# Summing the eight output tiles of a projection: adds on VectorE and three ones-matmuls behind the last tile, against eight ones-matmuls between the tiles

### What does this kernel compute?

```python
def _rmsnorm(x, g):
    y = x * lax.rsqrt(jnp.mean(x * x, axis=-1, keepdims=True) + EPS)
    return y * g
...
# first block: layer 0 (even0, ffn0), layer 1 (odd0, ffn1)
x = x + concat(mla, retention) @ w_out_even      # even0
x = x + conv_ffn(rmsnorm(x))                     # ffn0, ffn1
x = x + gla @ w_out_odd                          # odd0
# second block: layer 0 (even1), layer 1 (odd1)
h = layer_norm(DN_ALPHA * h + mix @ w_out, ...)  # even1, odd1
h = layer_norm(DN_ALPHA * h + hier_moe(h), ...)
```

### What does the change do?

The adds on VectorE are gone. Each tile, or its square, is multiplied by the matrix of ones by itself: after tile t, TensorE issues the sum of tile t-1, and the sum of tile 7 stands behind the last tile. In odd0 (`together=2`) the sums start after tile 2, with tiles 0 and 1. The squares go to two buffers in turn, each free again when the sum two tiles back is done. `dve_out` now calls `dve_ahead`, so that at the first tile of a chunk the scale of the next chunk is made ahead of the eviction instead of behind it. The hunks left out below only drop the last argument of the calls of `dve_out`.

```diff
--- before.py
+++ after.py
@@ -494,78 +494,53 @@
 OUT_BANKS = (4, 5, 6, 7)
 
 
-ADDED = 6
-
-
-def sums_at(k, then):
-
-    if then == "rms":
-        return [k.t(36)] + [k.t(37 if t % 2 else 39) for t in range(1, KT)]
-    return [k.t(38)] + k.x[1:]
-
-
-def pe_out(k, e, w, stage, name, act, then, free, tile=pe_tile):
+def pe_out(k, e, w, stage, name, act, then, free, tile=pe_tile, together=0):
+
 
     v, a, p = k.s(f"dve_{stage}"), k.s(f"act_{stage}"), k.s(f"pe_{stage}")
+
+    def total(i):
+        if then == "rms":
+            w.wait_ge(*a.past("square", i))
+            src = k.t(36 + i % 2)
+        else:
+            w.wait_ge(*v.past("out", i))
+            src = k.x[i]
+        e.matmul(k.PB[3][:, :], k.cst("ones"), src, start=i == 0, stop=i == KT - 1).then_inc(*p.up("total", i))
+
     for t in range(8):
         if t >= 4:
             w.wait_ge(*v.past("out", t - 4))
         else:
             free(OUT_BANKS[t])
         tile(k, e, w, name, t, act, k.PB[OUT_BANKS[t % 4]][:, :], t == 0)
+        if t >= max(together, 1) and then in ("rms", "mean"):
+            for i in range(0 if t == together else t - 1, t):
+                total(i)
     if then in ("rms", "mean"):
-        src = sums_at(k, then)
-        for t in (0, 6, 7):
-            if t == 0:
-                w.wait_ge(*v.past("added", ADDED - 1))
-            else:
-                w.wait_ge(*(a.past("square", t) if then == "rms" else v.past("out", t)))
-            e.matmul(k.PB[3][:, :], k.cst("ones"), src[t], start=t == 0, stop=t == 7).then_inc(*p.up("total", t))
+        total(7)
 
 
 def act_out(k, e, w, stage, name, then):
-    v, a = k.s(f"dve_{stage}"), k.s(f"act_{stage}")
+    v, a, p = k.s(f"dve_{stage}"), k.s(f"act_{stage}"), k.s(f"pe_{stage}")
     for t in range(8):
         act_ahead(k, e, w, name, t)
         if then == "rms":
             w.wait_ge(*v.past("out", t))
-            if t >= 3:
-                w.wait_ge(*v.past("added", t - 2))
-            e.activation(sums_at(k, then)[t], k.x[t], ACT.Square).then_inc(*a.up("square", t))
+            if t >= 2:
+                w.wait_ge(*p.past("total", t - 2))
+            e.activation(k.t(36 + t % 2), k.x[t], ACT.Square).then_inc(*a.up("square", t))
         elif then == "sum":
             w.wait_ge(*v.past("out", t))
             act_square_sum(k, e, w, t, k.x[t], stage, "xsum", t)
 
 
-def dve_added(k, e, w, stage, then, t):
-
-    v, a = k.s(f"dve_{stage}"), k.s(f"act_{stage}")
-    i = t - 1
-    if then in ("rms", "mean") and 1 <= i < ADDED:
-        src = sums_at(k, then)
-        if then == "rms":
-            w.wait_ge(*a.past("square", i))
-        else:
-            w.wait_ge(*v.past("out", i))
-        if i > 1:
-            w.wait_ge(*v.past("added", i - 1))
-        first = k.x[0] if then == "mean" and i == 1 else src[0]
-        e.tensor_tensor(src[0], first, src[i], ADD).then_inc(*v.up("added", i))
-
-
-def dve_out(k, e, w, stage, name, act, then):
+def dve_out(k, e, w, stage, name, act):
     v = k.s(f"dve_{stage}")
     for t in range(8):
-        i, q = place(name, t)
-        if q == 0:
-            dve_tile_scale(k, e, w, name, t, act)
-        if q == 1:
-            dve_lo(k, e, w, i + 1)
+        dve_ahead(k, e, w, name, t, act)
         sc = act_evac(k, e, w, name, t)
         e.scalar_tensor_tensor(k.x[t], k.PB[OUT_BANKS[t % 4]][:, :], sc, k.x[t], MUL, ADD).then_inc(*v.up("out", t))
-        if q == 0:
-            dve_scale(k, e, w, i + 1)
-        dve_added(k, e, w, stage, then, t)
 
 
 def act_log_sigmoid(k, e, w, sig, z, t1, *event):
...
@@ -1777,7 +1752,6 @@
         w.wait_ge(*k.s("pe_tile").past(m.down, t))
         w.wait_ge(*v.past("early", t))
         e.scalar_tensor_tensor(out, k.PB[LATE_BANKS[t % 2]][:, :], late, out, MUL, ADD).then_inc(*v.up("out", t))
-        dve_added(k, e, w, m.stage, m.then, t)
 
 
 def odd0_at(k):
@@ -2015,7 +1989,7 @@
         else:
             pe_tile(k, e, w, name, t, act, bank, False)
 
-    pe_out(k, e, w, "odd0", "w_out_odd", m.parts, "rms", free, tile)
+    pe_out(k, e, w, "odd0", "w_out_odd", m.parts, "rms", free, tile, 2)
 
 
 def odd0_act(k, e, w):
...
```

More of the change, by code:

```diff
@@ L1349, in even0_dve @@
     dve_parts(k, e, w, "even0", "mix", H, k.as_hi, k.as_lo)
-    dve_out(k, e, w, "even0", "w_out_even", k.given_parts("even0", "mix"), "rms")
+    dve_out(k, e, w, "even0", "w_out_even", k.given_parts("even0", "mix"))
 def even0_pool(k, e, w):
@@ L2235, in odd0_dve @@
         head_lo(i)
-    dve_out(k, e, w, "odd0", "w_out_odd", m.parts, "rms")
+    dve_out(k, e, w, "odd0", "w_out_odd", m.parts)
 def odd0_pool(k, e, w):
@@ L2952, in even1_dve @@
     w.wait_ge(*a.past("grow", 7))
-    dve_out(k, e, w, "even1", "w_out_even_2", m.parts, "mean")
+    dve_out(k, e, w, "even1", "w_out_even_2", m.parts)
     dve_layernorm(k, e, w, 0)
@@ L3783, in odd1_dve @@
     w.wait_ge(*a.past("grow", 7))
-    dve_out(k, e, w, "odd1", "w_out_odd_2", k.given_parts("odd1", "mix"), "mean")
+    dve_out(k, e, w, "odd1", "w_out_odd_2", k.given_parts("odd1", "mix"))
     dve_layernorm(k, e, w, 1)
```

### Where does the old version spend its time?

How to read it: one execution, slowest core, us unless ns; L and a number is a source line. 1 busy time by engine, 2 the same in 40 slices (tenths; PEclk the granted TensorE clock), 3 DMA queues, 4 the chain that set the end, 5 groups by cost and what they waited for, 6 DMA issues and landing times.

```text
span 2480.4 us, 29019 instructions
## 1 busy us (share of the span) xinstructions
PE 2269.9 (92%) x11286; PEld 1047.4 (42%) x11286; DVE 1273.3 (51%) x2489; ACT 1221.3 (49%) x2102; POOL 238.2 (10%) x323
## 2 busy tenths in 40 slices
PE   6989999999899999899999899969996999879984
PEld 2334653444343444344444446533333444343332
DVE  5456655445545556777654584652115736552213
ACT  6534555666547666566665664531115664331112
POOL 0000000000000420000000000112221002111231
PEclk9999999999999999999999999979997999779997
DMA  5220002222232210222223131439973220328996
GB/s 191 85 96 9 1 34 79 108 101 78 81 108 85 103 68 35 93 98 98 81 94 115 73 99 52 188 140 376 401 285 142 102 102 1 154 101 317 393 413 235
DMA packets 68105, 335.86 MB, mean 135 GB/s; under 512 B 12104, under 2 KB 12392, under 8 KB 53760
## 3 DMA queue, kind: packets, MB, share of 16 engines
q1 hardware_dynamic: 50800, 266.11, 28.2%
q0 software_dynamic: 17168, 67.90, 7.2%
HBM read 370.64 MB, written 23.07 MB: 159 GB/s over the span
## 4 chain that ended last, share of the span: by engine, by line
PE 78%; DVE 10%; ACT 6%; issue 3%; DMA 2%; POOL 0%; DVEq 0%; SPq 0%; POOLq 0%; ACTq 0%
PE PB L375 11%; PE PB L376 11%; PE PB L377 11%; PE PB L3166 9%; PE PB L3190 4%; PE PB L1642 3%; PE PB L1643 3%; PE PB L1644 3%; PE PB L394 2%; PE PB L395 2%; PE PB L396 2%; DVE WS L313 2%; ACT junk L254 1%; PE PB L3153 1%; DMA T<-moe_x,small 1%
## 5 line engine op out<-in xcount | busy, mean ns | idle before, releaser
L375 PE MATMUL PB<-AS,WS 128*128 128x512 f16 x1416 | 544.5, 385 | 41.0 <-DVE AS L445 16.4
L376 PE MATMUL PB<-AS,WS 128*128 128x512 f16 x1416 | 544.0, 384 | 0.0
L377 PE MATMUL PB<-AS,WS 128*128 128x512 f16 x1416 | 543.4, 384 | 0.0
L313 DVE SCALAR_TENSOR_TENSOR WS<-raw,sc,WS 128x1024 f16<-128x1024 f32 (+3 forms) x288 | 324.7, 1188 | 92.4 <-ACT WS L300 92.4
L300 ACT ACTIVATE WS<-raw,sc 128x1024 f16<-128x1024 f32 (+3 forms) x288 | 284.3, 1056 | 63.9 <-DVE sc L280 63.9
L254 ACT ACTIVATE junk<-raw 128x1024 f16<-128x1024 f32 (+3 forms) x288 | 280.5, 974 | 9.0 <-ACT junk L423 0.4
L3166 PE MATMUL PB<-T 128*64 128x512 f32 x768 | 234.6, 614 | 14.9 <-issue 12.2
L375 PEld LDWEIGHTS PB<-AS,WS 128*128 128x128 f16 x1416 | 139.5, 99 | 232.9 <-issue 26.7
L377 PEld LDWEIGHTS PB<-AS,WS 128*128 128x128 f16 x1416 | 140.1, 99 | 172.1 <-issue 8.8
L376 PEld LDWEIGHTS PB<-AS,WS 128*128 128x128 f16 x1416 | 139.6, 99 | 165.9 <-issue 8.0
L3251 ACT ACTIVATE T<-PB 128x256 f32<-128x256 f32 x32 | 12.3, 383 | 290.8 <-PE PB L3166 290.8
(11 more groups left out here) (612 smaller groups left out, 3440.8 us busy)
## 6 DMA issues: line engine op xcount, KB each, us to landing
T<-in_moe_up SPq DMA_DIRECT2D x26, 2048.0 KB
raw<-in_w_up SPq DMA_DIRECT2D x22, 2048.0 KB, 7.8
T<-in_moe_down SPq DMA_DIRECT2D x26, 1024.0 KB
raw<-in_w_down SPq DMA_DIRECT2D x16, 1408.0 KB, 5.9
raw<-in_w_in_even SPq DMA_DIRECT2D x8, 2048.0 KB, 7.9
raw<-in_w_in_odd SPq DMA_DIRECT2D x8, 2048.0 KB, 7.8
moe_y<-X SPq DMA_DIRECT2D x32, 512.0 KB
WS<-in_moe_up SPq DMA_DIRECT2D x6, 2048.0 KB
```

Of the source, the lines that this page charges most:

```text
L313: e.scalar_tensor_tensor(lo[q], raw[q], s, hi[q], MUL, SUB).then_inc(*k.s("dve_split").up("lo", i, q))
L375: e.matmul(bank, wh[:, q, c, :], act.hi[c], start=c == 0, stop=False)
L376: e.matmul(bank, wh[:, q, c, :], act.lo[c], start=False, stop=False)
L377: m = e.matmul(bank, wl[:, q, c, :], act.hi[c], start=False, stop=c == kt - 1)
```

### What were the times without the change?

| | |
|---|---|
| median time | 2479.75 us |
| profiled execution | 2482.16 us, span 2480.4 us, mean granted TensorE clock 0.955 |
| TensorE (PE) busy | 2269.9 us, 92% of the span |
| VectorE (DVE) busy | 1273.3 us, 51% |
| ScalarE (ACT) busy | 1221.3 us, 49% |
| chain that ended last | PE 78%, DVE 10%, ACT 6%, issue 3%, DMA 2% |
| L523, the ones-matmuls | 30 instructions (two for each of 15), 592 ns each |
| L553, the adds on VectorE | 25, 682 ns each |
| L534, the squares | 24, 630 ns each |

### What was expected?

TensorE was taken to bound the five output projections: 3 x 5.2 + 2 x 4.4 + 4.2 = 28.6 us more, of which two or so may be absorbed elsewhere. Predicted 2507.5 us, range 2501 to 2512.

### Faster or slower?

The edit cost 1.1% of the run time.

The changed kernel takes 2507.66 us (median of 4 runs, 2506.54 to 2509.45) beside 2480.95 us for the kernel before on the same chip: 26.7 us more, ratio 1.0106 with a 95% interval of 1.0087 to 1.0126. Its profiled execution has a span of 2501.2 us, mean granted clock 0.959, and itself took 2503.01 us.

A forecast was written before the change was run, and what follows sets the result against it.

The forecast's parts named there:

- The price of a sum: Output projections: each sum costs 0.86 us of TensorE, six inside each loop, 5.2 us per projection.
- The tails: Behind the last tile: RMS projections get nothing back; each of two mean projections gets 0.8 us, leaving 4.4.
- The adds that went away: VectorE: 25 adds of 0.68 us go, off the path, so they bring nothing.
- the rival by which the adds had been holding back weight splits: Removed adds (17 us) had delayed splits TensorE awaits; added matmuls fill idle time; end near 2475 us; chance of faster 0.02.
- The wait in odd0: odd0, before the sum of tile 1: TensorE waits some 4.2 us for square 1, delayed behind eviction 1.
- the sum of the prediction: All five output projections: 3 x 5.2 + 2 x 4.4 + 4.2 = 28.6 us more.
- two or so: Of the 28.6 us added, two us or so may be absorbed elsewhere in the kernel.

### Why was the prediction right, and the one term that it lacked?

The measured outcome is 26.7 us more (2507.66 against 2480.95 us). The forecast was 2507.5 us from a base of 2479.75, so 27.8 us more. The main cause is TensorE time for 30 sums with a matrix of ones (six in each of five output projections) that the change puts between tiles, where TensorE has no gap: 30 times 0.86 us, or 25.8 us. The second is a new wait in odd0, which with the slow clock behind it cost 6.9 us.

**The price of a sum.** A sum is one float32 matmul of a 128x512 tile with the matrix of ones, two instructions in the trace. The prediction took 0.86 us for one, from the distance between instructions and not from their 592 ns, and counted six per projection. That was right: tiles came 6.04 us apart instead of 5.18. With every sum issued twice they came 6.90 us apart and the kernel took 2537.99 us, 30.3 us more than the changed kernel, where 31 were expected.

**The tails.** Behind the last tile the sums of tiles 6 and 7 are left of three. The prediction said that the RMS projections (even0, ffn0, odd0) get nothing back from this, as the last sum still waits for the square of tile 7, and each mean projection (even1, odd1) 0.8 us. In even0 the first ScalarE instruction of the norm starts 2.83 us after the last tile both before (380.73 to 383.56) and after (384.25 to 387.08). In even1 0.6 us came back (3.40 to 2.80 us). With only the two mean projections changed the kernel took 2488.95 us, 7.8 us more than before, where 8.8 were expected.

**The adds that went away.** Twenty-five adds of 0.68 us left VectorE and brought nothing, as said: in the trace before, no wait of TensorE ends with one of them. The run with only the mean projections changed had ten of them fewer and was slower. So the rival by which the adds had been holding back weight splits, with an end near 2475 us, did not occur.

**The wait in odd0.** The prediction expected TensorE to idle about 4.2 us in front of the sum of tile 1; the profile shows 4.08 us idle, and counted by starts 4.25 us were lost. Tiles 0 and 1 end close together there, and the eviction of tile 1 (the VectorE instruction that adds it to x) stands behind the split of a weight chunk (four instructions, 4.87 us together), so its square is late. With the old order of the scale chain on VectorE 2.91 us of the 4.08 stayed, so 1.2 us of it come from the moved chain and most of it from the sum's place. With the sums of odd0 one tile later it was gone.

**What the sum lacked: the clock behind the wait.** The prediction put nothing for the clock. Sums 0 and 2 of odd0 start 13.76 us apart (982.21 to 995.97). Two sums of 0.86, a tile of 5.18 and the 4.25 us lost in the wait make 11.15; the other 2.6 us are the granted clock, 1.00 before the gap and 0.50 in the 4.7 us behind it. The Trainium skill (TensorE: Matmul & The Clock Gate, What's actually happening) says that the throttled state is the default and activity releases it; the trace agrees, with 0.50 right after the gap and 0.96 in the next 5 us. With the sums one tile later the clock stayed at 1.00 through the same matmuls, and odd0 was 7.6 us shorter. Some 0.8 us of this is a sum that this variant moves behind the last tile; the rest is the wait with its clock (4.25 + 2.6 = 6.9). The median was 2502.89 us, but its interval overlaps the changed kernel's, so this price rests on the traces.

**Why the total still fitted.** By the traces the five projections together grew by 28.8 us, against 28.6 in the sum of the prediction. That this is so close is partly luck. By stage, measured and in the sum: even0 5.0 and 5.2, ffn0 3.5 and 5.2, odd0 12.0 and 9.4, even1 4.9 and 4.4, odd1 3.4 and 4.4. The clock behind odd0's wait came on top, and ffn0 and odd1 gave as much back, because the clock happened to cost them more in the trace before than in the trace after. The "two or so" that the prediction took off as absorbed elsewhere had no place, and no run shows one.

In ffn0 TensorE waits twice: for the last inputs of the projection, and then for a weight split, which in both traces below is done 18.0 us after the first wait ends. Busy time and granted clock of TensorE behind the first and behind the second wait, in the kernel before and then with only the mean projections changed, where ffn0 has the code of before (columns: PE busy, PEclk, DMA share, GB/s):

```profile
623.73:627.73 4.00, 4.00 (x19) 1.00 0.00 0
641.68:645.88 4.20, 4.20 (x12) 0.61 0.80 274
```

```profile
622.97:626.97 4.00, 4.00 (x11) 0.57 0.00 0
640.94:644.94 4.00, 4.00 (x19) 1.00 0.78 259
```

Before, the slow stretch fell behind the second wait and lengthened the stage. In the other trace it fell in front of it, the second wait shrank from 3.54 to 1.87 us and hid it, and the stage took 360.71 us, not 362.36. The changed kernel did the same as the latter (0.58, then 1.00, second wait 1.90 us), and its 365.84 us are 5.1 above 360.71, which is six sums. odd1 starts behind a wait of 4.75 us; its first two stretches of 4 us had 0.50 and 0.77 before and 0.55 and 1.00 after, but again 0.50 and 0.77 with the sums of odd0 one tile later, where odd1 has the code of the changed kernel and took 52.25 us, not 51.14. The Trainium skill (TensorE: Matmul & The Clock Gate, What's actually happening) calls the number of slow matmuls run-variable; these traces of equal code agree.

even1 grew by more than 4.4 because less came back in its tail, and because its first sums found their input only just ready: the first two distances between sums are 6.18 and 6.14 us, not 6.04.

**What stays open.** The two profiled spans differ by 20.8 us only, less than the medians; the profiled execution of the changed kernel (2503.01 us) is below its other four (2506.54 to 2509.45). The traces put the other 8.0 us outside the projections, in code that did not change: the stretch from even1's norm to odd1's projection took 525.5 us before and 522.8 after, that from odd1's norm to the end 290.6 and 287.0, and even0's projection began 1.5 us sooner. In the four other traces these two long stretches took 524.3 to 525.9 and 287.3 to 289.7 us, so single traces spread by about 3 us in each. That the difference of the profiled pair is this spread, and not an effect of the change, is likely but was not tested.

### What carries over to other kernels?

A sum over partitions in float32 on the bound engine costs its full issue distance wherever the loop has no gap; adding tiles up first on an engine with slack, as the kernel before did, removes that cost. Work issued in order on TensorE needs its input ready at its place in the order, so look at what the eviction queues behind (here a weight split), and choose the lag from that. A wait of some 4 us on TensorE should be priced with the slower clock behind it, here 2.6 us on top of 4.25, unless another wait follows that hides it, as in ffn0. Before a stage of one trace is set against that of another, look at the clock in both: here equal code differed by up to 1.7 us in a stage.

### What did the runs show of the hardware?

One float32 128x512 matmul shows as two instructions that start 0.43 us apart, 0.86 us in all, four times the 0.216 us of a float16 one, at a granted clock of 1.00; mixed with float16 matmuls it still cost 0.86 us. A gap of 4.08 us on TensorE was followed by 4.7 us at a granted clock of 0.50, one of 3.22 us (every sum issued twice) by 4.7 us at 0.64, one of 2.91 us by 5.2 us at 0.73 on average. The first wait in ffn0, 3.15 to 3.18 us long in all six traces, was followed by 4 us at 0.57 to 0.62 in five of them and at 1.00 in the kernel before; the second, 1.9 us long in those five, by 4 us at 1.00.
